# Moving the hidden product of the block compression ahead of a weight slab, with its operands swapped

## The edit

The hidden product is made with its operands swapped: `w_cmp1` is now the stationary operand (128 columns) and `blk` the moving one (30 columns), where before `blk` was stationary (30 columns) and `w_cmp1` moving (128 columns). The result has the hidden dimension on the partitions, so the two transposes and their eviction go away, and the sigmoid and the product of the SiLU write 128 x 60 elements instead of 30 x 256. The product stands behind the slab `vo` 0 on TensorE, where it waits for the last block of GpSimd (`blk`, 1, 1), and the products with `w_cmp2` stand behind `vo` 1. The banks change from 3 and 2 to 4 and 5. On ScalarE the sigmoids go ahead of the splits for `vo` 1 and `vo` 2, on VectorE the evictions go behind `vo_out(0)` and `vo_out(1)`, and the turn for `k_tok` goes behind the slab `vo` 2.

```diff
--- before.py
+++ after.py
@@ -234,8 +234,6 @@
     b_vo = place(AT + 26 * KB, "b_vo", [P, 2 * M_W])
     ysT_hi = place(AT + 26 * KB, "ysT_hi", [P, KT, T], F32R)
     NSMALL = 8 + 3 * NH
-    hid_s = place(AT + 30 * KB, "hid_s", [NG * NCMP, 2, P])
-    hid_t = place(AT + 31 * KB, "hid_t", [NG * NCMP, 2, P])
     small1 = place(AT + 34 * KB, "small1", [P, KT, NSMALL])
     small1_parts = place(AT + 35 * KB, "small1_parts", [P, KT, 2, NSMALL], F32R)
     AT += 37 * KB
@@ -272,6 +270,7 @@
     hss = one("hss", [P, TT, MH])
 
     hid = one("hid", [P, 2, NG * NCMP])
+    hid_s = one("hid_s", [P, 2, NG * NCMP])
     kcT = one("kcT", [P, NG * NCMP])
     vc = one("vc", [NCMP, NG, ND])
     lc = one("lc", [P, TT, NH, NCMP])
@@ -1173,16 +1172,16 @@
             silu(n)
         split_hi(act, "vo", 0)
 
-        split_hi(act, "vo", 1)
         act.wait_ge(*ns_pe.done("hid"))
-        act.activation(hid_s[:, :, :], bank[3][0:NG * NCMP, 0:2 * P].rearrange("p (j n) -> p j n", j=2),
+        act.activation(hid_s[:, :, :], bank[4][:, 0:2 * NG * NCMP].rearrange("p (j n) -> p j n", j=2),
                        ACT.Sigmoid).then_inc(*ns_act.did("hid_s"))
         act.wait_ge(*in1_vec.done("gate_in"))
         act.activation(nsa_gate[:, :, :], gate_in[:, :, 8:32], ACT.Sigmoid).then_inc(*ns_act.did("gate"))
+        split_hi(act, "vo", 1)
+        split_hi(act, "vo", 2)
         act.wait_ge(*ml_pe.done("k_tok"))
         act.activation(k_tok[:, :, :], bank[5][:, :].rearrange("p (h d) -> p h d", h=MH),
                        ACT.Copy, scale=MD ** -0.5).then_inc(*ml_act.did("k_tok"))
-        split_hi(act, "vo", 2)
         split_hi(act, "vo", 3)
 
         def pair(b):
@@ -1701,27 +1700,24 @@
             split_lo(vec, "vo", j)
 
         vo_out(0)
+        vec.wait_ge(*ns_act.done("hid_s"))
+        tt_(hid[:, :, :], hid_s[:, :, :], bank[4][:, 0:2 * NG * NCMP].rearrange("p (j n) -> p j n", j=2), ALU.mult)\
+            .then_inc(*ns_vec.did("hid"))
         vo_out(1)
+        vec.wait_ge(*ns_pe.done("kcT"))
+        vec.tensor_copy(kcT[:, :], bank[5][:, 0:NG * NCMP]).then_inc(*ns_vec.did("kcT"))
+        vec.tensor_copy(vc[:, :, :], bank[5][0:NCMP, 128:128 + NG * ND].rearrange("p (g d) -> p g d", g=NG))\
+           .then_inc(*ns_vec.did("vc"))
         for c, b in enumerate((4, 7)):
             vec.wait_ge(*ml_act.done("yy", c))
             vec.wait_ge(*ml_pe.done("st", c))
             stt_(pT[:, c, :, :], yy[:, c, :, :], MD ** -0.5, bank[b][:, :].rearrange("p (h j) -> p h j", h=MH),
                  ALU.mult, ALU.mult).then_inc(*ml_vec.did("pT", c))
-        vec.wait_ge(*ns_act.done("hid_s"))
-        tt_(hid_t[:, :, :], hid_s[:, :, :], bank[3][0:NG * NCMP, 0:2 * P].rearrange("p (j n) -> p j n", j=2), ALU.mult)\
-            .then_inc(*ns_vec.did("hid_t"))
         vec.wait_ge(*ml_act.done("w_st"))
         evicted(vec, SLAB["vo"] + 1)
         tt_(wv[:, :, :], v1[:, 0, :, :], along(w_st[:, 0, :], MD + 1), ALU.mult).then_inc(*ml_vec.did("wv"))
         vo_out(2)
-        vec.wait_ge(*ns_pe.done("hidT"))
-        vec.tensor_copy(hid[:, :, :], bank[2][:, 0:2 * NG * NCMP].rearrange("p (j n) -> p j n", j=2))\
-           .then_inc(*ns_vec.did("hid"))
         vo_out(3)
-        vec.wait_ge(*ns_pe.done("kcT"))
-        vec.tensor_copy(kcT[:, :], bank[3][:, 0:NG * NCMP]).then_inc(*ns_vec.did("kcT"))
-        vec.tensor_copy(vc[:, :, :], bank[3][0:NCMP, 128:128 + NG * ND].rearrange("p (g d) -> p g d", g=NG))\
-           .then_inc(*ns_vec.did("vc"))
         for n, b in enumerate((5, 7)):
             vec.wait_ge(*ml_pe.done("inter", n))
             vec.wait_ge(*ml_act.done("num", 1, n))
@@ -2315,40 +2311,36 @@
         slabs(pe, "kv", slab_rows, x_parts, 0, 2)
         slabs(pe, "kv", slab_tokens, x_parts, 2, 3)
         slabs(pe, "vo", slab_tokens, x_parts, 0, 1)
+        pe.wait_ge(loads["cmp"], 16 * 6)
+        pe.wait_ge(*ns_pool.done("blk", 1, 1))
+        pe.wait_ge(*ml_vec.done("bc"))
+        for j in range(2):
+            for n in range(CMP_PAIRS):
+                ins = mm_(bank[4][:, j * NG * NCMP:(j + 1) * NG * NCMP], w_cmp1[:, j, n, :],
+                          blk[:, j, n, :, :].rearrange("p g c -> p (g c)"),
+                          start=(n == 0), stop=(n == CMP_PAIRS - 1))
+        ins.then_inc(*ns_pe.did("hid"))
         slabs(pe, "vo", slab_tokens, x_parts, 1, 2)
-        pe.wait_ge(*ml_vec.done("bc"))
+        pe.wait_ge(*ns_vec.done("hid"))
         pe.wait_ge(*ml_vec.done("yy", 1))
+        mm_(bank[5][:, 0:NG * NCMP], w_cmp2k[:, :, :].rearrange("p a d -> p (a d)"), hid[:, 0, :],
+            start=True, stop=True)
+        for g in range(NG):
+            ins = mm_(bank[5][0:NCMP, 128 + g * ND:128 + (g + 1) * ND], hid[:, 1, g * NCMP:(g + 1) * NCMP],
+                      w_cmp2v[:, :], start=True, stop=True)
+        ins.then_inc(*ns_pe.did("kcT"))
         pe.wait_ge(*ml_act.done("silu", 7))
         for c, b in enumerate((4, 7)):
             for h in range(MH):
                 ins = mm_(bank[b][:, h * P:(h + 1) * P], qk[:, 4 + h, c * P:(c + 1) * P], qk[:, h, c * P:(c + 1) * P],
                           start=True, stop=True)
             ins.then_inc(*ml_pe.did("st", c))
-        pe.wait_ge(loads["cmp"], 16 * 6)
-        pe.wait_ge(*ns_pool.done("blk", 1, 1))
-        pe.wait_ge(*setup_vec.done("cols", 1))
-        for j in range(2):
-            for n in range(CMP_PAIRS):
-                ins = mm_(bank[3][0:NG * NCMP, j * P:(j + 1) * P], blk[:, j, n, :, :].rearrange("p g c -> p (g c)"),
-                          w_cmp1[:, j, n, :], start=(n == 0), stop=(n == CMP_PAIRS - 1))
-        ins.then_inc(*ns_pe.did("hid"))
+        slabs(pe, "vo", slab_tokens, x_parts, 2, 3)
+        pe.wait_ge(*ns_vec.done("vc"))
         for h in range(MH):
             ins = pe.transpose(bank[5][:, h * P:(h + 1) * P], qk[:, 4 + h, 0:P], ident[:, :])
         ins.then_inc(*ml_pe.did("k_tok"))
-        slabs(pe, "vo", slab_tokens, x_parts, 2, 3)
-        pe.wait_ge(*ns_vec.done("hid_t"))
-        for j in range(2):
-            ins = pe.transpose(bank[2][:, j * NG * NCMP:(j + 1) * NG * NCMP], hid_t[:, j, :],
-                               ident[0:NG * NCMP, 0:NG * NCMP])
-        ins.then_inc(*ns_pe.did("hidT"))
         slabs(pe, "vo", slab_tokens, x_parts, 3, 4)
-        pe.wait_ge(*ns_vec.done("hid"))
-        mm_(bank[3][:, 0:NG * NCMP], w_cmp2k[:, :, :].rearrange("p a d -> p (a d)"), hid[:, 0, :],
-            start=True, stop=True)
-        for g in range(NG):
-            ins = mm_(bank[3][0:NCMP, 128 + g * ND:128 + (g + 1) * ND], hid[:, 1, g * NCMP:(g + 1) * NCMP],
-                      w_cmp2v[:, :], start=True, stop=True)
-        ins.then_inc(*ns_pe.did("kcT"))
         pe.wait_ge(*ml_act.done("k_tok"))
         pe.wait_ge(*ml_vec.done("wv"))
         E1 = MD + 1
```

## The program it belongs to

```python
k_c, v_c, k_s, v_s, k_w, v_w = kv[0], kv[1], kv[2], kv[3], kv[4], kv[5]
n_cmp = (T - CMP_BLOCK) // CMP_STRIDE + 1
cmp_start = jnp.arange(n_cmp) * CMP_STRIDE
cmp_idx = cmp_start[:, None] + jnp.arange(CMP_BLOCK)[None, :]

def compress(kx, j):
    blk = kx[:, :, cmp_idx] + pe_cmp[j]
    flat = blk.reshape(B, G, n_cmp, CMP_BLOCK * dh)
    return jax.nn.silu(flat @ w_cmp1[j]) @ w_cmp2[j]

kc_ = compress(k_c, 0)
vc_ = compress(v_c, 1)
...
lc = jnp.einsum('bgrqd,bgcd->bgrqc', qb, kc_) + ...   # needs kc_
p_c = masked_softmax(lc, cmp_end[None, :] <= t[:, None])
o_c = jnp.einsum('bgrqc,bgcd->bgrqd', p_c, vc_)       # needs vc_
```

## The kernel as it stood

| | before |
|---|---|
| median of 3 runs | 1082.11 us |
| range | 1082.08 to 1083.34 us |
| the profiled execution | 1082.11 us |
| its span | 1080.8 us |
| granted TensorE clock, mean | 0.986 |
| TensorE busy | 1038.5 us (96%) |
| VectorE busy | 673.5 us (62%) |
| ScalarE busy | 576.8 us (53%) |
| GpSimd busy | 39.2 us (4%) |
| share of TensorE in the chain that ended last | 85% |

### One profiled run, no edit

The page is one execution under the profiler, slowest core; times in us unless marked ns, Lnnn a source line. Parts: engine busy times, 40 slices in busy tenths (PEclk is TensorE's granted clock), DMA queues, the critical chain, the costliest instruction groups (busy, mean ns, idle before and its releaser), DMA issues.

```text
span 1080.8 us, 18481 instructions
## 1 busy us (share of the span) xinstructions
PE 1038.5 (96%) x7948; PEld 983.3 (91%) x7948; DVE 673.5 (62%) x892; ACT 576.8 (53%) x760; POOL 39.2 (4%) x49
## 2 busy tenths in 40 slices
PE   5999998998999999999999999999999989999998
PEld 4989987797999999899999988998999979999996
DVE  3855665474555555655484555746555669989992
ACT  3645375645343333564475553765434558777770
POOL 5001000000000000000010000100000000000000
PEclk9999998999999999999999999999999989999999
DMA  9675332256665565555453343553565918999981
GB/s 287 198 250 141 118 117 79 90 191 182 196 195 177 181 189 194 168 179 175 148 161 117 118 134 122 174 162 117 158 194 191 315 43 306 354 353 359 361 289 39
DMA packets 181039, 203.29 MB, mean 188 GB/s; under 512 B 10647, under 2 KB 171006, under 8 KB 180958
## 3 DMA queue, kind: packets, MB, share of 16 engines
q1 hardware_dynamic: 170672, 195.63, 56.3%
q10 hardware_dynamic: 8958, 3.57, 1.5%
q0 software_dynamic: 1328, 2.92, 0.9%
HBM read 200.51 MB, written 2.63 MB: 188 GB/s over the span
## 4 chain that ended last, share of the span: by engine, by line
PE 85%; DVE 5%; DMA 3%; ACT 3%; issue 2%; ACTq 1%; POOL 0%; SPq 0%; DVEq 0%; POOLq 0%
PE bank L562 72%; PE bank L665 2%; DVE w_lo L541 1%; ACT w_hi L534 1%; DMA rev_copies<-rev_rows 1%; PE bank L713 1%; DMA ring<-in_w_in 1%; PE bank L2709 1%; PE bank L2763 1%; PE bank L2416 1%; DMA ring<-in_w_o_mem 1%; PE bank L2332 1%; PE bank L703 1%; ACTq L1093 1%; PE bank L2478 1%
## 5 line engine op out<-in xcount | busy, mean ns | idle before, releaser
L541 DVE TENSOR_TENSOR w_lo<-ring,w_hi 128x2048 fp32r<-128x2048 f32 x182 | 416.9, 2294 | 246.3 <-ACT w_hi L534 246.0
L534 ACT ACTIVATE w_hi<-ring 128x2048 fp32r<-128x2048 f32 x182 | 348.3, 1915 | 153.0 <-PE bank L562 109.2
L562 PE MATMUL bank<-xT_hi,w_hi 128*128 128x256 f32 x896 | 256.8, 287 | 0.0
L562 PE MATMUL bank<-xT_hi,w_lo 128*128 128x256 f32 x896 | 253.9, 283 | 0.0
L562 PE MATMUL bank<-xT_lo,w_hi 128*128 128x256 f32 x896 | 253.9, 283 | 0.0
L562 PEld LDWEIGHTS bank<-xT_hi,w_hi 128*128 128x128 f32 x896 | 171.4, 191 | 3.5 <-issue 2.8
L562 PEld LDWEIGHTS bank<-xT_lo,w_hi 128*128 128x128 f32 x896 | 171.3, 191 | 0.8 <-issue 0.5
L562 PEld LDWEIGHTS bank<-xT_hi,w_lo 128*128 128x128 f32 x896 | 171.1, 191 | 0.0
L562 PE MATMUL bank<-w_hi,xT_hi 128*128 128x256 f32 x368 | 105.3, 286 | 3.4 <-DVE w_lo L541 3.3
L562 PE MATMUL bank<-w_lo,xT_hi 128*128 128x256 f32 x368 | 103.5, 281 | 0.0
L562 PE MATMUL bank<-w_hi,xT_lo 128*128 128x256 f32 x368 | 103.3, 281 | 0.0
(11 more groups left out here) (515 smaller groups left out, 1965.5 us busy)
## 6 DMA issues: line engine op xcount, KB each, us to landing
ring<-in_w_in SPq DMA_DIRECT2D x55, 1024.0 KB, 5.3
ring<-in_w_gate SPq DMA_DIRECT2D x31, 1024.0 KB, 6.1
ring<-in_w_up SPq DMA_DIRECT2D x31, 1024.0 KB, 6.3
ring<-in_w_down SPq DMA_DIRECT2D x31, 1024.0 KB, 5.5
ring<-in_w_out SPq DMA_DIRECT2D x8, 1024.0 KB, 5.1
ring<-in_w_mem_kv SPq DMA_DIRECT2D x8, 1024.0 KB, 5.8
ring<-in_w_branch SPq DMA_DIRECT2D x4, 1024.0 KB, 5.1
ring<-in_w_o_mem SPq DMA_DIRECT2D x4, 1024.0 KB, 5.4
```

Of the source, the lines that this page charges most:

```text
L534: act.activation(HIGHS[HI_SLOT[s]], RAWS[SLOT[s]], ACT.Copy).then_inc(w_hi_ready, 1)
L541: vec.tensor_tensor(LOWS[SLOT[s]], RAWS[SLOT[s]], HIGHS[HI_SLOT[s]].bitcast(F32), ALU.subtract).then_inc(w_lo_ready, 1)
L562: ins = pe.matmul(dst, a, b, start=(start and j + m == 0), stop=(stop and j == len(pairs) - 1 and m == 2), **kw)
```

## Measured

Run time went up by 1.2%.

| | before | after |
|---|---|---|
| median | 1082.09 us (4 runs) | 1095.13 us (4 runs) |
| range | 1081.3 to 1083.34 us | 1094.32 to 1096.66 us |
| ratio, 95% interval | | 1.0121 (1.0105 to 1.0138) |
| the profiled execution, its span | 1082.11 us, 1080.8 us | 1094.34 us, 1093.0 us |
| granted clock, mean | 0.986 | 0.977 |

The account below looks back on a forecast made before the run. The prediction took TensorE to bound the kernel where the change acts and summed wait +5.1, swapped product -3.3, two transposes -0.2 and clock dip +1.6 to +3.2 us, so 1085.3 us, with a range of 1083.4 to 1087.4 us.

Parts of the forecast that it names:

- the saving of the swapped product: Hidden product behind vo 0: 64 swapped records at 59 ns take 3.8 us instead of 7.10, a saving of 3.3 us.
- the dip of the clock: TensorE behind the 5.1 us wait: a clock dip like the one at vo 0, under hidden product and vo 1, +1.6 us.
- TensorE bounds this part: From 81.8 us on, waits lie on TensorE almost without a gap, so a microsecond added or taken should reach the end.
- wait 5.1 us for GpSimd's last block: Behind vo 0, ending at about 89.2 us, TensorE stands about 5.1 us until the blocks are ready at about 94.3 us.
- the work moved on the other engines costs nothing: The evictions on VectorE and ScalarE fall under vo 1 and cost nothing.
- The bound of 1088.6 us: Case in which the swapped records keep the old pace of 111 ns: the saving is gone and the kernel takes 1088.6 us.

## Afterwards

### Why the prediction was wrong

The kernel before took 1082.09 us, the changed one 1095.13 us, a ratio of 1.0121 (1.0105 to 1.0138). The prediction said 1085.3 us: slower, but by 3 us and not 13. Two terms of its sum were mis-sized: the saving of the swapped product, put at 3.3 us and at the full clock in fact 0.2 at most, and the dip of the clock, put at 1.6 us and in fact about 8.9. The main cause of the outcome is that the swapped hidden product, 128 stationary and 30 moving columns, runs no faster at the full clock than the old one, and holds TensorE's clock at half: 64 records took 13.83 us at a granted 0.50 (216 ns each), against 7.10 us at 1.00 before, and the slab behind them 7.79 against 5.84. That is 8.7 of the 13 us. The wait for GpSimd is 4.8 more.

- That TensorE bounds this part and passes every microsecond on: right. Between the end of the slab ahead and the start of the first merge slab 13.5 us were added, and the median grew by 13.0.
- That the product at its new place must wait 5.1 us for GpSimd's last block: right, the wait was 4.90 us, while GpSimd built the blocks without a pause.
- That the swapped records run at 59 ns and save 3.3 us: wrong, the first step that failed. With the operands swapped and the product left in its old place, 51 records started within 5.5 us at the full clock, 110 ns apart, against 111 ns of the old form (64 in 7.10 us). The swap saves nothing in the product itself. The prediction took its pace from the scores made with `kcT`, 32 records in 1.89 us. Those have 64 rows and go in turn to the lower and the upper 64 partitions (`lo = ND * (h % 2)`); the hidden product uses all 128 rows each time. Nearer rows stood in the trace of the kernel before: 16 score products of 128 rows, 128 stationary and 128 moving columns in 1.78 us, 111 ns each, and two of exactly the swapped shape, 0.23 us from the start of the first to the start of the next group. The Trainium skill, "TensorE: Matmul & The Clock Gate", in "LDWEIGHTS (loading the stationary operand)", puts a weight load at the number of stationary columns divided by 1.2 in ns, an estimate of 107 ns for 128 and 25 ns for 30. The recorded loads, which overlap the products, last 192 ns with 128 columns and 108 ns with 30 at the full clock: the difference of 84 ns agrees with the rule's 82, the durations themselves do not. That the load sets the pace of 110 ns is not shown, since the old form with its 30 stationary columns has the same pace. The same page says, under "The mechanism" of its part on tile positions, that weight loads overlap with running matmuls only where the row groups differ; the 59 ns of the alternating halves agree, but the recorded loads overlap running products on the full 128 rows as well, and no run here changed the rows alone, so that reason is argued and not shown.
- That the wait brings a dip of 1.6 us, as the one ahead of the slab `vo` 0 did: right of the wait, wrong of what stands behind it, and the larger miss. The earlier dip ended under a slab whose products have 256 moving columns. With the old operands moved to the new place, behind a wait of 5.19 us, the clock was back 4.3 us into the product and the product took 2.2 us more than before, near the forecast. With the swapped ones it stayed at 0.50 for all 13.83 us and 4.5 us of the next slab. The dip cost about 8.9 us, an estimate: 6.9 in the product, taking half of 13.83 as its time at the full clock, and 1.95 in the slab.
- That the swapped product does nothing to a full clock was taken for granted. With the operands swapped in the old place, and no more than 0.06 us of idle time in the 15 us ahead, the clock fell 5.8 us into the product and the kernel took 1084.54 us against 1080.52 us of before on that chip, a ratio of 1.0044 (1.0025 to 1.0063). So the swap costs time even without the move.
- That it is the number of moving columns that keeps the clock down behind the wait was shown, in one run, by reading the same 30 columns four times over, with the place, the wait and the stationary operand kept: the product took 9.42 us instead of 13.83, the slab behind it 5.61 instead of 7.79. The kernel took 1087.28 us, 6.8 us more than before on that chip, where the change as it stands cost 13.0.
- That the work moved on the other engines costs nothing: right but for about half a microsecond. Behind the slab `vo` 3 TensorE waited 0.55 us for copies on ScalarE, which the `w_cmp2` products had covered there.
- The bound of 1088.6 us for records at their old pace had the right pace and still fell short by 6.5 us, since it kept the short dip.

The move alone, behind the same wait, costs 0.71% (0.44 to 0.98), the swap alone 0.44% (0.25 to 0.63), both together 1.21%, measured against the kernel before on each chip: within the intervals the sum of the two.

Three things stay open. First, with the wait filled by 44 products of 256 moving columns the swapped product began at 1.00, but its clock fell 3 us in; 1.35 us of the wait was left, and that part was not separated. Second, the clock does not fall behind every wait: in that same profile the slab `vo` 0 took 5.92 us behind a wait of 2.8 us for its weights, where the profiles of the other five kernels show 7.2 to 7.4 us behind waits of 3.0 to 3.3 us. Whether the shorter wait was the reason is open, but such a dip is worth about 1.5 us, and single executions should not be compared at that size. Third, the rise of the clock under the repeated columns is from one execution, which shows only 5 us of them at the full clock; whether 120 moving columns would also leave a full clock alone for longer was not measured.

### What to carry to other kernels

Price a swap of operands by rows with the same number of partitions, of stationary and of moving columns, at the same clock, even if the trace holds only two of them; a row that fills the array in another way is no bound for it. A product of few moving columns under a full weight load looks busy in the busy share and can still bring the clock down for itself and for the slab behind it: look at the granted clock under such products first, and at what stands behind a wait before pricing its dip. Moving work to a point where its input is not ready cost the wait itself plus the clock, and gained nothing here, as the evictions that it brought forward were not on the path; only the two transposes went away, 0.2 us.

### What the runs showed of the hardware that was not expected

- TensorE's clock fell without a wait, with no more than 0.06 us of idle time in the 15 us ahead: under 64 records of 30 moving columns it went from 1.00 to 0.50 after 5.8 us, and came back 3.5 us into the slab behind, whose products have 256 moving columns. The median of seven executions of that kernel was 4.0 us above the kernel before on the same chip (1084.54 against 1080.52 us).
- At 0.50 those records took 216 ns each (13.83 us for 64), at 1.00 they took 110 ns, and with 120 columns 113: neither the swap of 30 stationary and 128 moving columns for 128 and 30, nor four times the moving columns, changed the pace by more than 3 ns.
- Repeating the moving columns four times made the product 4.4 us shorter (9.42 us against 13.83), since the clock rose, although each record moves four times as much (one run).
